# Tile 0 ahead of tile 1 at a layer border and in the last down-projection, and the first loads in order of need

### What is the reference?

```python
hn = rmsnorm(h, pre_norm_g)                    # h = meta tokens and x
qa, ka, va, ga, qb, kb, vb, gb = split(hn @ w_in)
y = concat(gqa(qa, ka, va) * silu(ga), diff_attn(qb, kb, vb) * silu(gb)) @ w_out
h = (h + rmsnorm(y, post_norm_g))[:, 16:]      # the border between the blocks
z = rms_norm(h, norm_mix) @ w_in_2             # q, k, v, u, gate_a, gate_b
x = h + (gate_a * (attn(q, k, v) @ w_branch_a) + gate_b * (pool(u) @ w_branch_b)) @ w_out_2
g, u = split(rms_norm(x, norm_ffn) @ w_gate_up)
x = x + (silu(g) * u) @ w_down                 # the last down-projection
out = rms_norm(x, norm_final)
```

### Which lines change?

It has three parts. At the start, x^T and the first weight block are loaded in smaller parts in turn, the second weight block's load is issued ahead of the constants, the 2 MB load of `xres` moves behind the fourth block, `gcol` comes by ScalarE's queue, and the sums of squares of x no longer come from `xres` and `metax`: ScalarE squares `xt` in place, VectorE folds it to four of the sixteen slices, and TensorE adds over partitions by products with a column. Eleven products of zeros run ahead instead of fifteen. At the border, the last two pieces with `w_out` are done for tile 0 and then for tile 1, and the row factor, the residual and the first transposes go tile by tile. In the last down-projection all eight pieces are kept (four in rooms that had held `hboth`), tile 0 is finished over all columns ahead of tile 1, eight banks hold the sums, and the norm, the scaling and the stores go tile by tile, two stores of each tile from SyncE and two from ScalarE.

The core of the diff:

```diff
+            def pieces_by_tile(banks, stat, slots, kt0):
+                for i in range(TT):
+                    for n, slot in enumerate(slots):
+                        for k in range(2):
+                            hi, lo = whi[:, slot, k, :], wlo[:, slot, k, :]
+                            sh, sl = stat(kt0 + 2 * n + k, i)
...
+                    if i == 0:
+                        done.then_inc(y_tile0, 1)
...
+            def sum_squares():
+                bank = aux_bank()
+                minus_half = half[:, 0:1]
+                pe.wait_ge(sums1, 3)
+                for i in range(TT):
+                    for n, kt in enumerate((0, 1, 8, 9)):
+                        nc.tensor.matmul(bank[:, i:i + 1], xt[:, kt, i * P:(i + 1) * P], minus_half, start=n == 0, stop=n == 3)
+                nc.tensor.matmul(bank[0:META, 2:3], metasum[:], minus_half, start=True, stop=True).then_inc(aux_ready, 1)
+                aux_used("sumsq", (var1, 1))
...
-            for _ in range(15):
+            for _ in range(11):
...
                     if b == 1 and j == 1:
+                        sum_squares()
+                    if b == 1 and j == 2:
                         pe.wait_ge(ident_in, 16)
                         pe.wait_ge(rstd1, 1)
                         broadcast_r(ss, "rbc", meta=True)
...
-            for s in range(G_H1, G_H1 + 2):
-                h1_chunk(s)
-                transpose_group(s, xres, 2 * (s - G_H1))
+            for i in range(TT):
+                for k in range(2):
...
+                    pe.wait_ge(h1_ready, 2 * i + k + 1)
+                    for m in range(2):
+                        kt = 2 * k + m
+                        bank, at = banks[k][m]
+                        done = nc.tensor.transpose(bank[:, at + i * P:at + (i + 1) * P], xres[:, i, kt * P:(kt + 1) * P], ident)
...
+            pe.wait_ge(stat_ready, G_FF + 2 * last + 2)
+            for i in range(TT):
+                if i:
+                    pe.wait_ge(down_added, 4 * last)
+                for j in range(8):
+                    if i == 0:
+                        pe.wait_ge(lo_ready, 8 * (Q_TAIL + 2) + j + 1)
+                    o = last_banks[i][j // 2]
...
+                    if j % 2 == 1:
+                        done.then_inc(tile_done, 1)
...
             for u in range(1, 4):
-                x_part(u + 1)
-                sp.dma_start(raw[:, u], first[u]).then_inc(raw_in[u], 16)
+                for k in range(2):
+                    x_part(2 * u + k)
+                    sp.dma_start(raw[:, u, 2 * k:2 * k + 2], first[u][:, 2 * k:2 * k + 2]).then_inc((first_in[u], raw_in[u])[k], 16)
             sp.dma_start(metat[:], t["meta_t"]).then_inc(metat_in, 16)
             sp.dma_start(ident, t["start_c"][:, 0:P]).then_inc(ident_in, 16)
-            sp.dma_start(xres[:], t["x"][0].rearrange("(i p) d -> p i d", p=P)).then_inc(xres_in, 16)
-
+            halved_block(1, w1, W1[1][2] * CW)
...
+                if q == 3:
+                    sp.dma_start(xres[:], t["x"][0].rearrange("(i p) d -> p i d", p=P)).then_inc(xres_in, 16)
...
                     if b == 1 and j < 2:
-                        act.wait_ge(xres_in, 16)
-                        nc.scalar.activation((vb, qta)[j][:].rearrange("p a b -> p (a b)")[:, 0:D], xres[:, j, :], ACT.Square,
-                                             accum_out=ss[:, j:j + 1]).then_inc(squares1, 1)
+                        act.wait_ge(stat_ready, G_X + 4 + 4 * j)
+                        y = xt[:, 8 * j:8 * j + 8, :]
+                        nc.scalar.activation(y, y, ACT.Square).then_inc(squares1, 1)
...
+            def last_add(i, m):
+                cs = slice(m * CW, (m + 1) * CW)
+                dve.wait_ge(tile_done, 4 * i + m + 1)
+                x = xres[:, i, cs]
+                nc.vector.tensor_tensor(x, last_banks[i][m][:], x, ALU.add).then_inc(down_added, 1)
+                dve.wait_ge(down_added, 4 * last + 4 * i + m + 1)
+                nc.vector.tensor_tensor(outb[:, i, cs], x, gfin[:, cs], ALU.mult).then_inc(out_gained, 1)
+
+            def finish_tile(i):
+                total(sso[:, i, :], r4[:, i:i + 1], last_var, last_sq, i + 1)
+                dve.wait_ge(last_rstd, i + 1)
+                dve.wait_ge(out_gained, 4 * i + 4)
+                for c in OUT_V[i]:
+                    o = outb[:, i, c * CW:(c + 1) * CW]
+                    nc.vector.tensor_scalar(o, o, r4[:, i:i + 1], None, ALU.mult).then_inc(out_ready, 1)
```

More of the change, by code:

```diff
@@ L256, in build @@
         gfin = place("gfin", [P, D], at=o_r + 32768)
+        late_hi = place("late_hi", [P, 4, 2, CW], F32R, at=o_h)
+        late_lo = place("late_lo", [P, 4, 2, CW], F32R, at=o_h + 16384)
         fgate = place("fgate", [P, TT, CW], at=o_ybuf)
@@ L309, in build @@
         aux_ready = sem("aux_ready")
-        x_in = [sem(f"x_in{c}") for c in range(len(XT_PARTS))]
-        first_in, first_hi, first_lo = sem("first_in"), sem("first_hi"), sem("first_lo")
+        x_in = [sem(f"x_in{s}") for s in range(8)]
+        first_in = [sem(f"first_in{u}") for u in range(4)]
+        w00_in, first_hi, first_lo = sem("w00_in"), sem("first_hi"), sem("first_lo")
         xres_in, metat_in = sem("xres_in"), sem("metat_in")
-        meta_in, start_in, ident_in, consts_in = sem("meta_in"), sem("start_in"), sem("ident_in"), sem("consts_in")
+        start_in, ident_in, consts_in = sem("start_in"), sem("ident_in"), sem("consts_in")
         lam_in, grow_in, poolw_in, gfin_in = sem("lam_in"), sem("grow_in"), sem("poolw_in"), sem("gfin_in")
@@ L418, in stat_home, with late_slot, y_squares @@
             return hhi[:, k:k + 2, :], hlo[:, k:k + 2, :], 32 + k
-        def y_squares(act, b):
-            act.wait_ge(piece_used, 8 * b + 8)
+        last_banks = [[aux[0], aux[1], sbank[0], sbank[1]], [acc[0][0], acc[0][1], acc[1][0], acc[1][1]]]
+        def late_slot(w, late, j):
+            return late[:, j] if j < 4 else w[:, j - 4]
+        def y_squares(act, b, tiles=range(TT)):
             c = b - Q_WOUT
-            for i in range(TT):
+            for i in tiles:
+                if c == 3 and i == 0:
+                    act.wait_ge(y_tile0, 1)
+                else:
+                    act.wait_ge(piece_used, 8 * b + 8)
                 if c or i:
@@ L487, in aux_used @@
                 uses[0] += 1
+            def pieces_by_tile(banks, stat, slots, kt0):
[4 more added lines that the diff above has]
+                            sh, sl = stat(kt0 + 2 * n + k, i)
+                            nc.tensor.matmul(banks[i][:], sh, hi, start=False, stop=False)
+                            nc.tensor.matmul(banks[i][:], sh, lo, start=False, stop=False)
+                            done = nc.tensor.matmul(banks[i][:], sl, hi, start=False, stop=n == len(slots) - 1 and k == 1)
+                        if i == 1:
+                            done.then_inc(piece_used, 1)
+                    if i == 0:
+                        done.then_inc(y_tile0, 1)
             def piece(slot, first, last, banks, stat, kt0):
@@ L769, in _ @@
                         pe.wait_ge(*use_taken(n - 2))
+                    if c == 3 and j == 6:
+                        pe.wait_ge(lo_ready, g + 2)
+                        pieces_by_tile(acc[n % 2], y_stat, (g % 4, (g + 1) % 4), 12)
+                        break
                     pe.wait_ge(lo_ready, g + 1)
@@ L792, in _ @@
                     late(pe, b, j, transpose_group, aux_bank, aux_used)
-                    if c == 0:
+                    if c == 0 and j:
                         pe.wait_ge(stat_ready, G_H1 + j + 1)
@@ L801, in _ @@
                     elif c == 0:
-                        piece_turned(j, acc[n % 2], hhi, hlo)
+                        piece_turned(j, acc[n % 2], hhi, hlo, first=((h1_first_lo, 1), (stat_ready, G_H1 + 1)) if j == 0 else None)
                     else:
@@ L917, in _ @@
                 piece(j % 4, j % 2 == 0, j % 2 == 1, acc[(U_TAIL + 1 + m) % 2], f_stat(0), 2 * (j % 2))
[L918 to L925, removed]
+            pe.wait_ge(stat_ready, G_FF + 2 * last + 2)
[3 more added lines that the diff above has]
+                for j in range(8):
+                    if i == 0:
+                        pe.wait_ge(lo_ready, 8 * (Q_TAIL + 2) + j + 1)
+                    o = last_banks[i][j // 2]
+                    for k in range(2):
+                        hi, lo = late_slot(whi, late_hi, j)[:, k, :], late_slot(wlo, late_lo, j)[:, k, :]
+                        sh, sl = f_stat(1)(2 * (j % 2) + k, i)
+                        nc.tensor.matmul(o[:], sh, hi, start=j % 2 == 0 and k == 0, stop=False)
+                        nc.tensor.matmul(o[:], sh, lo, start=False, stop=False)
+                        done = nc.tensor.matmul(o[:], sl, hi, start=False, stop=j % 2 == 1 and k == 1)
+                    if j % 2 == 1:
+                        done.then_inc(tile_done, 1)
         @block.sync
@@ L990, in _ @@
```

(159 more changed lines are left out.)

51 lines of the change are left out of this document (27 added, 24 removed).

### Where does the old version spend its time?

How to read it: one execution, slowest core, us unless ns; L and a number is a source line. 1 busy time by engine, 2 the same in 40 slices (tenths; PEclk the granted TensorE clock), 3 DMA queues, 4 the chain that set the end, 5 groups by cost and what they waited for, 6 DMA issues and landing times.

```text
span 1795.2 us, 23268 instructions
## 1 busy us (share of the span) xinstructions
PE 1765.2 (98%) x9259; PEld 1504.1 (84%) x9259; DVE 1041.3 (58%) x1284; ACT 816.2 (45%) x1156; POOL 120.9 (7%) x145
## 2 busy tenths in 40 slices
PE   7999999999899999999999999999999999999997
PEld 7999777888798888888888888888888888888886
DVE  4545775455566466567777554554555555555556
ACT  5334566544453545444444444444444344344344
POOL 0104463000000023000000000000000000000000
PEclk9999999999999999999999999999999999999999
DMA  9554434365486545556665556555555555555552
GB/s 324 183 172 150 135 131 141 120 209 188 141 256 191 164 141 162 154 180 190 191 193 194 187 182 214 197 187 187 187 190 184 200 196 181 194 187 188 198 189 80
DMA packets 210940, 324.66 MB, mean 181 GB/s; under 512 B 6048, under 2 KB 103968, under 8 KB 210336
## 3 DMA queue, kind: packets, MB, share of 16 engines
q1 hardware_dynamic: 208608, 320.31, 54.0%
q10 hardware_dynamic: 2256, 3.28, 0.6%
HBM read 321.47 MB, written 2.10 MB: 180 GB/s over the span
## 4 chain that ended last, share of the span: by engine, by line
PE 53%; issue 41%; ACT 1%; SPq 1%; POOL 1%; DVE 1%; DMA 1%; POOLq 0%; DVEq 0%
PE acc L536 14%; PE acc L537 7%; PE acc L496 7%; PE acc L498 7%; PE acc L497 7%; PE acc L524 2%; PE acc L525 2%; PE acc L523 2%; PE aux L663 1%; PE aux L595 1%; DMA raw<-w_in 1%; ACT whi L1053 1%; PE scores L614 1%; PE aux L640 1%; PE acc L510 0%
## 5 line engine op out<-in xcount | busy, mean ns | idle before, releaser
L1423 DVE TENSOR_TENSOR wlo<-raw,whi 128x1024 fp32r<-128x1024 f32 x591 | 729.1, 1234 | 645.6 <-ACT whi L1053 644.6
L1053 ACT ACTIVATE whi<-raw 128x1024 fp32r<-128x1024 f32 x591 | 625.4, 1060 | 712.1 <-PE acc L498 470.4
L496 PE MATMUL acc<-whi,hboth 128*128 128x512 f32 x832 | 325.6, 391 | 0.0
L498 PE MATMUL acc<-whi,hboth 128*128 128x512 f32 x832 | 324.0, 389 | 0.0
L497 PE MATMUL acc<-wlo,hboth 128*128 128x512 f32 x832 | 323.7, 389 | 0.0
L536 PE MATMUL acc<-hboth,whi 128*128 128x512 f32 x832 | 294.5, 398 | 0.0
L537 PE MATMUL acc<-hboth,wlo 128*128 128x256 f32 x832 | 231.8, 279 | 0.0
L536 PEld LDWEIGHTS acc<-hboth,whi 128*128 128x128 f32 x832 | 156.1, 188 | 36.9 <-issue 1.7
L496 PEld LDWEIGHTS acc<-whi,hboth 128*128 128x128 f32 x832 | 156.2, 188 | 32.8 <-issue 1.0
L498 PEld LDWEIGHTS acc<-whi,hboth 128*128 128x128 f32 x832 | 156.2, 188 | 32.7
L497 PEld LDWEIGHTS acc<-wlo,hboth 128*128 128x128 f32 x832 | 156.3, 188 | 32.0
(11 more groups left out here) (258 smaller groups left out, 2308.2 us busy)
## 6 DMA issues: line engine op xcount, KB each, us to landing
raw<-w_in SPq DMA_DIRECT2D x115, 1024.0 KB, 5.4
raw<-w_gate_up SPq DMA_DIRECT2D x88, 1024.0 KB, 4.9
raw<-w_down SPq DMA_DIRECT2D x44, 1024.0 KB, 5.1
raw<-w_out SPq DMA_DIRECT2D x32, 1024.0 KB, 5.1
raw<-w_branch_a SPq DMA_DIRECT2D x8, 1024.0 KB, 5.4
raw<-w_branch_b SPq DMA_DIRECT2D x8, 1024.0 KB, 5.4
xres<-x SPq DMA_DIRECT2D x1, 2048.0 KB, 15.5
bias<-rel_rows ACTq DMA_DIRECT2D x2, 1024.0 KB, 8.9
```

The costliest lines, as they stand in the source:

```text
L496: nc.tensor.matmul(banks[i][:], sh, hi, start=start, stop=False)
L498: done = nc.tensor.matmul(banks[i][:], sl, hi, start=False, stop=stop)
L1053: nc.scalar.activation(whi[:, j % 4], raw[:, j // 2, 2 * (j % 2):2 * (j % 2) + 2, :], ACT.Copy).then_inc(hi_ready, 1)
L1423: nc.vector.tensor_tensor(wlo[:, j % 4], raw[:, j // 2, 2 * (j % 2):2 * (j % 2) + 2, :], whi[:, j % 4].bitcast(F32), ALU.subtract).then_in ...
```

### How long did it take before?

| | |
|---|---|
| time, median of 3 runs | 1796.91 us (1796.76 to 1797.35) |
| the profiled execution | 1796.94 us, span 1795.2 us |
| TensorE matmul busy | 1765.2 us (98%) |
| TensorE weight load busy | 1504.1 us (84%) |
| VectorE busy | 1041.3 us (58%) |
| ScalarE busy | 816.2 us (45%) |
| TensorE busy in the first and the last of 40 slices | 7 tenths each |
| DMA | 324.66 MB, mean 181 GB/s; 324 GB/s in the first slice |

### Faster or slower?

The edit saved 0.87% of the run time.

The changed kernel takes 1781.11 us (median of 4 runs, 1780.6 to 1781.59) against 1796.84 us before: ratio 0.9913, 95% interval 0.99 to 0.9925, which is 15.7 us faster. The profiled execution took 1780.86 us; its span is 16.6 us shorter than the one before.

A forecast was written before the change was run, and what follows sets the result against it. TensorE is busy 98% of the span, so only its idle places can give time back. Start 8, border 2.8 and end 3.5 us sum to 14.3 us off, giving 1782.6 us, between 1779.5 and 1787.5.

The forecast's parts named there:

- Start: Ahead of and in the second block: earlier weights and a later-asked row factor, less the added column sums, save 8 us net.
- The wait of 6.4 us for the second block's weights: Before the second block's first product: TensorE idles 6.38 us for weights queued behind xres; 6.4 us come back.
- The finer loads: At the start: loading in smaller parts gives back perhaps 0.5 us.
- slow first piece: Second block, after the weights' wait: 24 matmuls, each up to 0.14 us longer; about 2 us come back.
- The narrow column products: At the start: nine narrow products for the column sums cost about 1.5 us, estimated from 0.68 us for four records.
- the row factor's wait: In the second block: the factor is asked for one piece later, which gives back 0.7 us.
- Border: From the last product with w_out into the w_in_2 block: 2 us off 6.5, plus 0.8 for a warmer clock.
- The clock: At the border: slow matmuls behind the waits run at a warmer clock, 0.8 us off.
- End: After the last product: only tile 1's work is left, with two stores on each of two queues; 3.5 us off.
- The way to the other side: Blocks three to five: displaced loads and late VectorE splits bring three 6.4 us stalls, about 1802 us; slower had chance 0.02.

### Why was the prediction right, and where a step of it was not?

It forecast 1782.6 us, between 1779.5 and 1787.5; measured were 1781.11. The main cause of the 15.7 us is that TensorE waits less at three places, and runs its first products behind two of these waits at the full granted clock: in the profiled executions, whose spans differ by 16.6 us, 8.0 us came from the start, 4.5 us from the border between the two blocks and 4.2 us from the end, and the 1298 us between border and end changed by 0.02.

- **Start: 8 us forecast, 8.0 measured, and in part by luck.** The wait of 6.4 us for the second block's weights went as forecast, but smaller terms missed and made up for each other. The finer loads were put at 0.5 us; with them and four products of zeros fewer ahead, the first block ended at 31.8 us instead of 33.2, which is 1.4 us, and the two were not tried apart. The block's slow first piece gave 2.4 us for about 2. The narrow column products cost 1.9 us (34.81 to 36.71) where 1.5 had been worked out from nine records at 0.17 us; the trace has 18 records for the nine products.
- **The step that failed at the start is the row factor's wait.** It was put at 0.7 us saved, as the factor is asked for one piece later, but 0.65 us of waiting came back there: behind the column products, GpSimd worked on the factors from 37.2 to 40.5 us, and the piece in between ended at 40.0.
- **The sum also does not show that the start's main terms hang together.** Before, two chains stood behind one another: the weights waited in the queue behind the 2 MB of `xres`, and the row factor was worked out from `xres` by the engine that also split those weights. With the new load order alone, in the kernel before, the wait only moved to the row factor and grew to 11.9 us, and the kernel became 5.9 us slower. With the column products alone, in the changed kernel with `xres` ahead again, the weights' wait was back with 6.4 us, the second block's third piece began 1.9 us later than in the kernel before, and 11.3 us of time were lost against the changed kernel. With the clock alone held up by idle products, in the kernel before, the second block's first piece took 3.1 us instead of 5.4, but the row factor still came at 45.7 us and the start became 1.6 us longer; with 2.1 us gained at the border the time stayed. So at the start neither the order nor the column products were worth anything alone: the factor had to be freed from `xres` so that `xres` could go to the back.
- **Border: 2.8 us forecast, 4.5 in the profiled execution.** The time from the last product with `w_out` to the first with `w_in_2` fell by 2.6 us where 2 had been put. With the last two pieces with `w_out` done for both tiles together again, and nothing else changed, it rose from 3.92 to 6.07 us, so tile 0's lead makes 2.15 of it. The clock was the term sized too small: the first piece behind the border went from 4.82 to 2.95 us, 1.9 us where 0.8 had been put without a working. Not every execution keeps that: in the profiles of three later kernels with the border unchanged, that piece took 4.4 us. Where it is fast, about 0.5 of the 1.9 us are lost again to a wait of the third piece.
- **End: 3.5 us forecast, 4.2 measured.** Only one tile's work was to be left, with its four stores on two queues. With all stores back on one queue, the stretch from the last product to the end was 7.54 us instead of 7.53; with both tiles finished together again it was 10.13. Finishing tile 0 first makes 2.6 of the 4.2 us. The Trainium skill, page "DMA: Bandwidth & Descriptors", section "Issuing engines are not separate DMA queues", states that starting transfers from several engines saves only the issuing time; the run agrees, with 0.01 us. The other 1.6 us lie between the kernel before and the one with the tiles together, and were not taken apart by a run. Most of them pass before any store: the first store is issued 2.9 us after the last product there (1774.77 less 1771.87), 4.4 before (1787.91 less 1783.51). What a second queue is worth with eight stores left was not tried.
- **The way to the other side did not happen.** Loads pushed behind weights were to starve the blocks after the second. From the second block's third piece (49.72 us before, 41.56 after) to the end of the products with `w_out` the lead of 8.2 us shrank by 0.2 only.

The span became 16.6 us shorter and the median time 15.7. Of the difference of 0.9 us, 0.5 lie outside the span: the profiled executions took 1.74 us more than their span before and 2.26 us after. The other 0.35 us are the distance of the two profiled executions from the medians. What the 0.5 us are, and how often the border's first piece is fast in the timed runs, stays open.

### What carries over to other kernels?

Before a load is moved forward, follow every chain that hangs on the one it overtakes: the wait may only move to the next chain and grow, and the gain comes when both are cut in one change. Where a norm follows the last product, finishing one tile of rows ahead of the other takes half of the adds, scalings and stores out of the time after the product (2.6 us here); with four stores left, a second queue for them added nothing. Idle products that keep the clock up pay only where no other wait stands right behind them: at the border of the kernel before they gained 2.1 us, at its start, where the wait for the row factor came next, they lost 1.6.

### What had not been expected of the hardware

The granted clock after nearly the same waits is not the same from profile to profile. At the border, waits of 1.74 and 0.79 us with four transposes between them left the clock at 1.00 in the changed kernel (first piece 2.95 us). In three kernels with the same border, and waits of 1.73 and 0.78 us, it fell for part of the first piece to a mean of 0.62 (4.40 to 4.45 us). What decides it was not tried. The windows of the two kernels that differ at the end only, tiles together and one queue:

```profile
469.79:474.24 4.45, 4.45 (x25) 4.45 (x26) 4.23 (x7) 1.38 (x3) 0.00 (x0) 0.62 0.00 0
```

```profile
469.79:474.19 4.40, 4.40 (x25) 4.40 (x26) 4.18 (x7) 1.37 (x3) 0.00 (x0) 0.62 0.00 0
```

TensorE runs the column products as two records each (16 records for eight products of one column, 1.84 us), that is 0.23 us for one product.
